# Three-pass u tiles and reused memory in the first mixer of a hybrid diffusion step

## The chip, the cores and the metric

The kernel runs on one core of one Trainium2 chip, in one launch. The metric is the device time of that core in microseconds, the median over several runs. The kernel before takes 1887.03 us (three runs, 1885.57 to 1890.57).

## The reference, cut to what matters

The program is one inference step of two layers over 128 context and 512 latent tokens, 640 in all, with a model width of 1024. Layer 0 mixes with a gated MLP (A) beside a Conformer convolution (B); layer 1 mixes with RWKV-7 and attention; each layer ends in a gated feed-forward part with a short convolution. The mixer of layer 0 is the place of the change:

```python
def mixer_ab(h, w_in, w_out, v_g, v_b, ws, bs, conv_w, conv_b, norm_g):
    z = h @ w_in                                   # 640 x 1024 by 1024 x 2048
    za = jax.nn.gelu(z[..., :2 * A_DIM])
    u, v = za[..., :A_DIM], za[..., A_DIM:]
    v = layernorm(v, v_g, v_b).reshape(bsz, n // CHUNK, CHUNK, A_GROUPS, A_GROUP_DIM)
    v = jnp.einsum('gpq,bnqgc->bnpgc', ws, v) + bs.T[None, None, :, :, None]
    ya = u * v.reshape(bsz, n, A_DIM)
    zb = z[..., 2 * A_DIM:]
    glu = zb[..., :B_DIM] * jax.nn.sigmoid(zb[..., B_DIM:])
    yb = jax.nn.silu(rmsnorm(dwconv(glu, conv_w, conv_b), norm_g))   # 31 taps
    return jnp.concatenate([ya, yb], -1) @ w_out
```

The scale, shift and gate of every layer come from `modulation`: silu of the conditioning vector times a 1024 by 6144 matrix, for both layers 12 products of 1024 by 1024.

## The kernel before

Activations are kept feature-major: 128 features on the partitions, 640 tokens along the row, eight such blocks for a width of 1024. A weight tile covers 128 output features (128 x 1024 numbers, 512 KB). SyncE fetches the tiles into two slots, `wslot[:, 0]` and `wslot[:, 1]`, in turn.

Most products are made of rounded parts. `tile_hi` (ScalarE, L254) copies a weight tile into the rounded type, `tile_lo` (GpSimd, L259) subtracts that from the original, and TensorE sums three products: high by high, high by low, low by high (`product_of_parts`, L220 to L222). Once the low part of a tile is made, its slot can take the next tile. `h_hi` and `h_lo` are the same parts of the activations. The u tiles are an exception: `u_tile` (L725) multiplies the plain float32 tile with plain `h`, 16 matmuls of 128x320 a tile. Plain float32 matmuls appear as two records each in the profile, rounded ones as one.

The first mixer runs in an order that is written out by hand for each engine:

- TensorE (`ab_pe`): eight gate tiles (glu, in three passes); five v tiles (L705, plain float32, from `h` and `vw`); four u tiles; the mix over tokens (`mix`, L737); then the eight tiles of w_out. Between them stand modulation products (`mod_pe`, L366), which use 48 modulation slices of 1 MB, numbered 0 to 47, four slices a turn.
- In the middle of the last u tile, between its halves, stands `sum_of_conv` (L714): it sums the squares of the convolution over the features. It waits for `conv_sum` from VectorE.
- VectorE (`ab_dve`): the gate, the 31 taps of the convolution (L902) for four blocks, the statistics of v, then the sum of the squares that ScalarE has made (L961, L969, L971), then the reciprocal of the root (L525), the normed convolution (L976), ya (L993, L999) and the low parts of y (L987).
- ScalarE (`ab_act`): Gelu of v (L811), squares of the convolution, the root for the v statistics (L841), Gelu of u (L816), then `tile_hi` of the first w_out tile, and **behind it** the root `rs` (`root_act`, L419), Gelu of the last u tile, and the Silus.
- GpSimd (`ab_pool`): low parts of the weight tiles; in `ab_dve` the taps are split so that some of them wait for the low parts of gate tiles 3 to 7 (`after_low_part_of`).
- SyncE (`ab_sp`): one list of transfers in order. Each has a wait of its own in front, and what follows stands behind it. Tile 8 to 11 are the u tiles, tile 12 is the first of w_out. A slice of the modulation goes into one of three slots in turn; it waits until the slice that was there has been used (`mod_used`). Slice 39 and 40 stand ahead of tile 12 in the list.

All of these work in one arena of 38528 numbers per partition. `h` is at 0 to 5119, `h_hi` and `sq` at 5120 to 10239, `h_lo` at 31360, `ycat` and, earlier, `vw` at 20720, `y_hi` at 0, `y_lo` at 10256.

Of the kernel before, what the change touches and what calls it, by code (L numbers as in the profile page):

```python
# [22 lines left out]
P = 128  # L23
# [86 lines left out]
def build(nc, io):  # L110
    ctx = ExitStack()
    with ctx:
# [29 lines left out]
        def region(at, *shape):  # L142
            n = int(np.prod(shape))
            assert at + n <= ARENA, (at, n)
            v = arena[:, at:at + n]
            if len(shape) == 2:
                v = v.rearrange("p (a b) -> p a b", a=shape[0])
            if len(shape) == 3:
                v = v.rearrange("p (a b c) -> p a b c", a=shape[0], b=shape[1])
            return v  # L150
# [150 lines left out]
        vrow = region(26352, AD)  # L301
        bsg = region(26864, 4, P)
        vw = region(20720, KD, AD)
        sg = region(29936, T)
        lnst = region(30576, NT, 6)
        lnmv = region(30606, NT, 2)
# [24 lines left out]
        mod_used, mod_done = sem("mod_used"), sem("mod_done")  # L331
        mrow_ready, mcol_ready = sem("mrow_ready"), sem("mcol_ready")
        mrow = region(29424, 2, 256)
        FIRST_OF_U = 34

        def mod_slot(j):
            if j < FIRST_TILES:
                return region(10240 + 2048 * j if j < FIRST_TILES - 1 else 27376, 2, TURN, 256)
            return region((36480, 27376, 10240 if j < FIRST_OF_U else 7712)[(j - FIRST_TILES) % MOD_RING], 2, TURN, 256)

        def mod_arrival(j):
            if j < FIRST_TILES:
# [6 lines left out]
        def mod_sp(sp, j):  # L349

            if j >= FIRST_TILES:
                before = {8: 0, 9: 8, 10: 1}.get(j, j - MOD_RING + 1)
                if before:
                    sp.wait_ge(mod_used, before)
            sp.dma_start(mod_slot(j), io["mod_w"][j].rearrange("p (k q c) -> p k q c", k=2, q=TURN)).then_inc(mod_arrival(j)[0], 16)

        def mod_pe(pe, *js):
# [272 lines left out]

        def ab_tiles():
            ab["glu"] = stream(io["ab_w"], 0, GLU_TILES, NARROW, split=True)
            ab["u"] = stream(io["ab_w"], GLU_TILES, U_TILES, NARROW)
            ab["out"] = stream(io["w_out"], 0, KD, NARROW, split=True)

        def ab_sp(sp):

            def tile(n):

                if n >= 2:  # L640
                    if n - 2 < GLU_TILES:
                        sp.wait_ge(lo_ready, n - 1)
                    elif n - 2 < GLU_TILES + U_TILES:
                        sp.wait_ge(product, n - 1)
                    else:
                        sp.wait_ge(lo_ready, n - 1 - U_TILES)
                src = io["ab_w"][n] if n < GLU_TILES + U_TILES else io["w_out"][n - GLU_TILES - U_TILES]
                sp.dma_start(wslot[:, n % 2, 0:NARROW], src).then_inc(w_in[n % 2], 16)

            def mod(*js):  # L650
                for j in js:
                    mod_sp(sp, j)

            mod(*range(FIRST_TILES))
            tile(0)
            tile(1)
            for name, dst in (("ws_t", wsT), ("v_rows", vrow), ("bs_rows", bsg)):
                sp.dma_start(dst, io[name]).then_inc(loaded, 16)
            mod(8, 9, 10)
            for n in range(2, GLU_TILES):  # L660
                tile(n)
                mod(2 * n + 7, 2 * n + 8)
                if n == 3:
                    for hh in range(2):
                        ks = slice(KD // 2 * hh, KD // 2 * (hh + 1))
                        sp.dma_start(vw[:, ks, :], io["ab_v"][:, ks, :]).then_inc(v_in, 16)
            tile(8)
            mod(23, 24)
            tile(9)
            mod(*range(25, 37))  # L670
            tile(10)
            mod(37, 38)
            tile(11)
            mod(39, 40)
            tile(12)
            mod(41)
            tile(13)
            mod(42)
            tile(14)
            tile(15)  # L680
            mod(43, 44)
            tile(16)
            mod(45, 46)
            tile(17)
            mod(47)
            tile(18)
            tile(19)

        def ab_pe(pe):
# [19 lines left out]
            def sum_of_conv():  # L709

                pe.wait_ge(vtm_ready, NT)
                pe.wait_ge(conv_sum, 1)
                for hh in range(2):
                    last = nc.tensor.matmul(ps[:, 4 + hh, 0:HALF], ones, sq[:, 0, hh * HALF:(hh + 1) * HALF], start=True, stop=True)  # L714
                last.then_inc(sum_ready, 1)

            def u_tile(n):
                i, s = n // 2, n % 2
                take(pe, ab["u"], i, s)
                w = wslot[:, s, 0:NARROW].rearrange("p (k m) -> p k m", k=KD)  # L720
                for hh in range(2):
                    if n == U_TILES - 1 and hh:
                        sum_of_conv()
                    for k in range(KD):
                        last = nc.tensor.matmul(ps[:, 2 * s + hh, 0:HALF], w[:, k, :], h[:, k, hh * HALF:(hh + 1) * HALF],  # L725
                                                start=(k == 0), stop=(k == KD - 1))
                last.then_inc(product, 1)

            def mix(g):
# [69 lines left out]
        def ab_act(act, st):  # L799
# [19 lines left out]
            def squares_of_conv(pair):  # L819
                act.wait_ge(conv_ready, pair + 1)  # L820
                for k in (2 * pair, 2 * pair + 1):
                    for a, b, v in GROUPS:
                        last = square_act(act, sq[:, k, a:b], conv[:, k, a + PAD * v:b + PAD * v])
                    last.then_inc(sq_ready, 1)

            warm(act, ACT.Sigmoid)
# [7 lines left out]
            warm(act, ACT.Gelu_apprx_tanh)  # L834
            for t in range(NT):
                gelu_of_v(t)
                if t % 2:
                    mod_act(act, 6 + t // 2)
            squares_of_conv(0)
# [1 line left out]
            nc.scalar.activation(lnmv[:, :, 1], lnmv[:, :, 1], ACT.Sqrt, bias=eps_c[:, 0:1]).then_inc(std_ready, 1)  # L841
            warm(act, ACT.Gelu_apprx_tanh)
            gelu_of_u(0)
            mod_act(act, 8)
            gelu_of_u(1)
            squares_of_conv(1)
            gelu_of_u(2)
            tile_hi(act, ab["out"], 0, 0)
# [29 lines left out]
        def ab_dve(dve, st):  # L878
# [79 lines left out]
            st.wait()  # L958
            dve.sem_inc(conv_ready, 1)
            dve.wait_ge(sq_ready, KD + 2)  # L960
            st(nc.vector.tensor_tensor(sq[:, 0, :], sq[:, 0, :], sq[:, 1, :], ALU.add))  # L961
            dve.wait_ge(std_ready, 1)
            st(nc.vector.reciprocal(lnmv[:, :, 1], lnmv[:, :, 1]))
            st.wait()
# [1 line left out]
                nc.vector.tensor_scalar(vtm[:, t, :], vtm[:, t, :], lnmv[:, t, 0:1], lnmv[:, t, 1:2], ALU.subtract,  # L966
                                        ALU.mult).then_inc(vmul_ready, 1)
            dve.wait_ge(sq_ready, KD + KA)
            st(nc.vector.tensor_tensor(sq[:, 2, :], sq[:, 2, :], sq[:, 3, :], ALU.add))  # L969
            st.wait()  # L970
            nc.vector.tensor_tensor(sq[:, 0, :], sq[:, 0, :], sq[:, 2, :], ALU.add).then_inc(conv_sum, 1)  # L971
            mod_dve(dve, st, 8)
            rms_dve(dve, st, 1)
            for k in range(KA):
# [36 lines left out]
        def ab_pool(pool, st):  # L1011
            pool.wait_ge(mod_used, FIRST_TILES)
            pool.memset(glu[:, :, :], 0.0).then_inc(pads_ready, 1)
            parts_pool(pool, ab["glu"], GLU_TILES)
            for s in range(2):
                tile_lo(pool, ab["out"], 0, s)
            last_parts_pool(pool, ab["out"], KD, 0, ffn[0, 0, "up"])
# [2000 lines left out]
```

## Time and profile before

| | |
|---|---|
| median of 3 runs | 1887.03 us |
| the profiled execution | 1891.42 us, its span 1889.4 us |
| PE (TensorE) busy | 1779.5 us, 94% |
| DVE (VectorE) | 1030.6 us, 55% |
| ACT (ScalarE) | 790.4 us, 42% |
| POOL (GpSimd) | 654.3 us, 35% |
| mean granted TensorE clock | 0.977 of full |

Times in the rows are microseconds from the span's start. "L12" is line 12 of the kernel. In a timeline a row in brackets ends with the idle time of the engine before it and what ended that. The clock (PEclk) is the share of 2.4 GHz that was granted. The first mixer's part with which the change deals lies between 127 and 260 us.

### The profile page before, as it was taken

Reading aid. Unit: us, or ns where it says so; the run is one execution under the profiler, and the core shown is the slowest. Engines: PE = TensorE matmul, PEld = TensorE weight load, DVE = VectorE, ACT = ScalarE, POOL = GpSimd, SP = SyncE. Lnnn points to the kernel's source line nnn. Section 1 sums busy time; section 2 is a strip of 40 time slices with the busy share of each in tenths; the row PEclk is TensorE's granted clock in tenths of the full one; section 3 lists DMA queues with packets and bytes.
Section 4 is the critical chain, followed back from the end, with each engine's and each line's share of the span. In section 5 each row is a group of like instructions: output and inputs, shape, how many; then the busy total and the mean of one; then the engine's idle time right before and its main releaser. Section 6 shows DMA issues by size and latency. Waiting matters only on the chain.

```text
span 1889.4 us, 44179 instructions
## 1 busy us (share of the span) xinstructions
PE 1779.5 (94%) x18240; PEld 1621.6 (86%) x18240; DVE 1030.6 (55%) x1826; ACT 790.4 (42%) x1310; POOL 654.3 (35%) x368
## 2 busy tenths in 40 slices
PE   5899899999999999899999798898899999999996
PEld 3775699999999999777888677777799999999996
DVE  4499845444134444894766777685454542144513
ACT  3211434544134543614745445454345552155521
POOL 1310144434334445401111334343544443244442
PEclk7999999999999999989999999999899999999998
DMA  9666532222222222112111000000122222122221
GB/s 366 267 240 232 208 123 76 70 78 88 68 67 74 70 88 69 63 34 70 35 46 63 3 4 4 4 4 4 51 73 72 78 77 81 66 76 69 90 77 56
DMA packets 35347, 159.70 MB, mean 85 GB/s; under 512 B 3936, under 2 KB 4448, under 8 KB 28560
## 3 DMA queue, kind: packets, MB, share of 16 engines
q1 hardware_dynamic: 32832, 152.02, 23.0%
q10 hardware_dynamic: 1872, 3.61, 0.5%
q8 instruction: 106, 1.74, 0.4%
q0 software_dynamic: 512, 2.13, 0.3%
q14 instruction: 25, 0.20, 0.0%
HBM read 154.73 MB, written 3.01 MB: 83 GB/s over the span
## 4 chain that ended last, share of the span: by engine, by line
PE 82%; DVE 8%; issue 4%; ACT 2%; POOL 2%; DMA 1%; SPq 0%; DVEq 0%; PEldq 0%; POOLq 0%; PEld 0%; ACTq 0%
PE ps L220 18%; PE ps L222 18%; PE ps L221 18%; PE ps L2055 4%; PE ps L2000 2%; PE ps L705 2%; PE ps L2090 2%; PE ps L725 2%; PE ps L366 2%; PE ps L1262 1%; DMA arena<-in_mod_w 1%; PE ps L2041 1%; PE ps L1552 1%; PE ps L1554 1%; PE ps L1553 1%
## 5 line engine op out<-in xcount | busy, mean ns | idle before, releaser
L259 POOL TENSOR_TENSOR w_lo<-wslot,w_hi 128x1024 fp32r<-128x1024 f32 x130 | 313.4, 2411 | 676.4 <-ACT w_hi L254 672.8
L220 PE MATMUL ps<-xa_hi,w_hi 128*128 128x322 f32 (+1 forms) x1440 | 446.1, 310 | 0.0
L222 PE MATMUL ps<-xa_hi,w_lo 128*128 128x322 f32 (+1 forms) x1440 | 446.0, 310 | 0.0
L221 PE MATMUL ps<-xa_lo,w_hi 128*128 128x322 f32 (+1 forms) x1440 | 445.0, 309 | 0.0
L254 ACT ACTIVATE w_hi<-wslot 128x1024 fp32r<-128x1024 f32 x130 | 138.0, 1063 | 347.6 <-PE ps L222 289.5
L220 PEld LDWEIGHTS ps<-xa_hi,w_hi 128*128 128x128 f32 x1440 | 271.8, 189 | 0.2
L221 PEld LDWEIGHTS ps<-xa_lo,w_hi 128*128 128x128 f32 x1440 | 271.3, 188 | 0.2
L222 PEld LDWEIGHTS ps<-xa_hi,w_lo 128*128 128x128 f32 x1440 | 271.1, 188 | 0.0
L220 PE MATMUL ps<-hid_hi,d_hi 128*128 128x320 f32 x704 | 218.0, 310 | 3.9 <-POOL hid_lo L1139 3.9
L222 PE MATMUL ps<-hid_hi,d_lo 128*128 128x320 f32 x704 | 216.1, 307 | 0.0
L221 PE MATMUL ps<-hid_lo,d_hi 128*128 128x320 f32 x704 | 215.6, 306 | 0.0
L1111 DVE SCALAR_TENSOR_TENSOR arena<-arena,par 128x641 f32<-128x641 f32 x88 | 101.4, 1153 | 203.7 <-ACT arena L1064 203.7
L612 DVE SCALAR_TENSOR_TENSOR x<-ps,mod,x 128x128 f32 (+1 forms) x144 | 54.5, 433 | 242.8 <-PE ps L222 242.8
L259 POOL TENSOR_TENSOR d_lo<-wslot,d_hi 128x1408 fp32r<-128x1408 f32 x32 | 103.5, 3234 | 139.1 <-ACT d_hi L254 139.1
L2277 ACT ACTIVATE arena<-ps 128x320 f32<-128x320 f32 (+3 forms) x258 | 91.6, 396 | 129.9 <-DVE arena L2466 60.8
L220 PEld LDWEIGHTS ps<-hid_hi,d_hi 128*128 128x128 f32 x704 | 132.1, 188 | 4.9 <-POOL hid_lo L1139 4.9
L221 PEld LDWEIGHTS ps<-hid_lo,d_hi 128*128 128x128 f32 x704 | 132.1, 188 | 0.0
L222 PEld LDWEIGHTS ps<-hid_hi,d_lo 128*128 128x128 f32 x704 | 131.9, 187 | 0.0
L2466 DVE TENSOR_TENSOR arena<-ps,wslot 128x256 f32<-128x256 f32 (+2 forms) x184 | 81.2, 472 | 74.8 <-PE ps L2055 52.4
L254 ACT ACTIVATE d_hi<-wslot 128x1408 fp32r<-128x1408 f32 x32 | 44.3, 1383 | 176.0 <-PE ps L222 175.9
L1139 POOL TENSOR_TENSOR hid_lo<-arena,hid_hi 128x640 f32 (+1 forms) x44 | 58.3, 1324 | 164.8 <-ACT hid_hi L1071 164.8
L902 DVE SCALAR_TENSOR_TENSOR arena<-arena,par 128x655 f32<-128x655 f32 x120 | 103.8, 933 | 16.5 <-POOL w_lo L259 7.7
(240 smaller groups left out, 3447.7 us busy)
## 6 DMA issues: line engine op xcount, KB each, us to landing
arena<-in_mod_w SPq DMA_DIRECT2D x48, 1024.0 KB, 6.9
wslot<-in_ffn_up SPq DMA_DIRECT2D x88, 512.0 KB, 3.4
wslot<-in_ffn_down SPq DMA_DIRECT2D x32, 704.0 KB, 4.1
wslot<-in_cd_w SPq DMA_DIRECT2D x22, 512.0 KB, 3.5
wslot<-in_w_out SPq DMA_DIRECT2D x16, 512.0 KB, 3.6
wslot<-in_ab_w SPq DMA_DIRECT2D x12, 512.0 KB, 8.0
x<-in_x_fm SPq DMA_DIRECT2D x2, 1280.0 KB, 7.5
out_y<-arena ACTq DMA_DIRECT2D x8, 320.0 KB, 2.4
```

Source lines behind the costliest of these rows:

```text
L220: nc.tensor.matmul(out, wh[:, m], hi[:, kk, t], start=(kk == first), stop=False)
L221: nc.tensor.matmul(out, wh[:, m], lo[:, kk, t], start=False, stop=False)
L222: last = nc.tensor.matmul(out, wl[:, m], hi[:, kk, t], start=False, stop=(kk == (k_all - 1 if end is None else end)))
L254: nc.scalar.activation(tile_parts(base, s)[0][:, :], wslot[:, s, 0:tile_cols[base]], ACT.Copy).then_inc(hi_ready, 1)
L259: pool.tensor_tensor(wl[:, :], wslot[:, s, 0:tile_cols[base]], wh[:, :], ALU.subtract).then_inc(lo_ready, 1)
L612: last = nc.vector.scalar_tensor_tensor(out=x[:, i * 2 + s, a:b], in0=cut(s, a, b), scalar=mod[:, i * 2 + (at + s), v:v + 1], in1=x[:, i * ...
L902: st(nc.vector.scalar_tensor_tensor(out=conv[:, k, :], in0=glu[:, k, bass.ds(i + first, CONV)], scalar=par[:, bass.ds(i * KA + (PAR["b_w"] ...
L1111: st(nc.vector.scalar_tensor_tensor(out=yv[:, s, :], in0=up[:, s, 0:FFU - 2], scalar=par[:, bass.ds(i + (cw + s * KF), 1)], in1=yv[:, s, : ...
L1139: pool.tensor_tensor(hid_lo[:, i, :], hid, hid_hi[:, i, :], ALU.subtract).then_inc(hid_parts, 1)
L2055: last = nc.tensor.matmul(single_bank(key)[to, c, :], lhs[at, c + g * HC, :], rhs[at, c + g * HC, :], start=True, stop=True)
L2277: nc.scalar.activation(out, src, f, **how).then_inc(emptied["act"], 1)
L2466: nc.vector.tensor_tensor(out, src, in1, op).then_inc(emptied["dve"], 1)
```

## The change

The four u tiles become split tiles like all others: a high part by ScalarE, a low part by GpSimd, and three passes from `h_hi` and `h_lo` instead of one product of plain float32 from `h`. SyncE fetches tile n when the low part of tile n-2 is ready, for all n. ScalarE makes the high parts behind the Gelus of v tiles 1 and 2 and of u tiles 0 and 1.

Since `h` is not read after the v tiles, slices 34 and 37 go into its memory (at 0, not at 7712), and slice 34 waits for the last v product. `h_hi` is read until the last u product, so the squares of the convolution move from `sq` to `csq`, which lies where `vw` was, and slice 40, the first to go to 7712, waits for the product of the last u tile.

```diff
+        csq = region(20720, KA, T)
...
-        FIRST_OF_U = 34
+        FIRST_OF_U, FIRST_OF_MIX = 34, 40
...
-            return region((36480, 27376, 10240 if j < FIRST_OF_U else 7712)[(j - FIRST_TILES) % MOD_RING], 2, TURN, 256)
+            return region((36480, 27376, 10240 if j < FIRST_OF_U else 0 if j < FIRST_OF_MIX else 7712)[(j - FIRST_TILES) % MOD_RING], 2, TURN, 256)
...
+                if j == FIRST_OF_U:
+                    sp.wait_ge(v_made, NT)
+                if j == FIRST_OF_MIX:
+                    sp.wait_ge(product, 2 * ab["u"] + U_TILES)
...
-            ab["u"] = stream(io["ab_w"], GLU_TILES, U_TILES, NARROW)
+            ab["u"] = stream(io["ab_w"], GLU_TILES, U_TILES, NARROW, split=True)
...
-                    if n - 2 < GLU_TILES:
-                        sp.wait_ge(lo_ready, n - 1)
-                    elif n - 2 < GLU_TILES + U_TILES:
-                        sp.wait_ge(product, n - 1)
-                    else:
-                        sp.wait_ge(lo_ready, n - 1 - U_TILES)
+                    sp.wait_ge(lo_ready, n - 1)
...
             def u_tile(n):
                 i, s = n // 2, n % 2
-                take(pe, ab["u"], i, s)
-                w = wslot[:, s, 0:NARROW].rearrange("p (k m) -> p k m", k=KD)
+                take_parts(pe, ab["u"], i, s)
+                wh, wl = tile_parts(ab["u"], s)
                 for hh in range(2):
                     if n == U_TILES - 1 and hh:
                         sum_of_conv()
+                    t, out = slice(hh * HALF, (hh + 1) * HALF), ps[:, 2 * s + hh, 0:HALF]
                     for k in range(KD):
-                        last = nc.tensor.matmul(ps[:, 2 * s + hh, 0:HALF], w[:, k, :], h[:, k, hh * HALF:(hh + 1) * HALF],
-                                                start=(k == 0), stop=(k == KD - 1))
+                        m = slice(k * P, (k + 1) * P)
+                        nc.tensor.matmul(out, wh[:, m], h_hi[:, k, t], start=(k == 0), stop=False)
+                        nc.tensor.matmul(out, wh[:, m], h_lo[:, k, t], start=False, stop=False)
+                        last = nc.tensor.matmul(out, wl[:, m], h_hi[:, k, t], start=False, stop=(k == KD - 1))
...
             for t in range(NT):
                 gelu_of_v(t)
+                if t in (1, 2):
+                    tile_hi(act, ab["u"], 0, t - 1)
...
             gelu_of_u(0)
+            tile_hi(act, ab["u"], 1, 0)
             mod_act(act, 8)
             gelu_of_u(1)
+            tile_hi(act, ab["u"], 1, 1)
...
             parts_pool(pool, ab["glu"], GLU_TILES)
+            for j in range(U_TILES):
+                tile_lo(pool, ab["u"], j // 2, j % 2)
```

The other lines of the diff write `csq` for `sq` in `sum_of_conv`, `squares_of_conv` and the three additions of VectorE.

## Rows read from the trace of the kernel before

**Rows 1.** The page, part 4: the chain that ended last, by engine.

```profile
PE 82%; DVE 8%; issue 4%; ACT 2%; POOL 2%; DMA 1%; SPq 0%; DVEq 0%; PEldq 0%; POOLq 0%; PEld 0%; ACTq 0%
```

**Rows 2.** Chain of waits, 60 to 260 us: start, us, what.

```profile
173.93 8.81 PE ps L725 x32
195.50 8.81 PE ps L725 x32
209.81 1.09 PE ps L714 x4
211.75 4.17 DVE rs L525
231.40 0.27 PE ps L221
```

**Rows 3.** Timeline, TensorE: start, us, engine, line, operation, tiles, count.

```profile
65.91 0.41 PE L220 MATMUL ps<-h_hi,w_hi 128*128 128x320 f32 x1
72.91 0.31 PE L222 MATMUL ps<-h_hi,w_lo 128*128 128x320 f32 x1
...
216.13 4.73 PE L737 MATMUL ps<-arena 128*128 128x128 f32 x40
```

**Rows 4.** Timeline, VectorE, from the u tiles to the root.

```profile
181.89 21.19 DVE L902 SCALAR_TENSOR_TENSOR arena<-arena,par 128x655 f32<-128x655 f32 x26 [0.56 <-DVE amul L396]
207.33 0.83 DVE L971 TENSOR_TENSOR arena<-arena 128x640 f32<-128x640 f32 x1
```

**Rows 5.** Timelines of GpSimd and VectorE; last: line L902 from 100 to 112 (min/median/max).

```profile
87.28 2.42 POOL L259 TENSOR_TENSOR w_lo<-wslot,w_hi 128x1024 fp32r<-128x1024 f32 x1 [3.84 <-ACT w_hi L254]
87.32 3.07 DVE L902 SCALAR_TENSOR_TENSOR arena<-arena,par 128x655 f32<-128x655 f32 x1 [0.25 <-DVE arena L902]
...
109.58 2.65 POOL L259 TENSOR_TENSOR w_lo<-wslot,w_hi 128x1024 fp32r<-128x1024 f32 x1 [11.67 <-ACT w_hi L254]
209.20 2.36 POOL L259 TENSOR_TENSOR w_lo<-wslot,w_hi 128x1024 fp32r<-128x1024 f32 x1 [96.97 <-ACT w_hi L254]
...
222.72 2.98 DVE L987 TENSOR_TENSOR y_lo<-arena,y_hi 128x640 fp32r<-128x640 f32 x1
...
L902 DVE SCALAR_TENSOR_TENSOR arena<-arena,par x13: 891/895/3058, 99.5 to 109.9; 128x655 f32<-128x655 f32 x13
```

**Rows 6.** Timeline, ScalarE, from the v tiles to the last u tile.

```profile
144.88 0.60 ACT L811 ACTIVATE arena<-ps 128x512 f32<-128x512 f32 x1 [8.55 <-PE ps L705]
...
180.75 0.30 ACT L841 ACTIVATE arena<-arena,eps_c 128x5 f32<-128x5 f32 x1 [5.53 <-DVEq L955]
...
208.06 1.06 ACT L254 ACTIVATE w_hi<-wslot 128x1024 fp32r<-128x1024 f32 x1 [2.76 <-DMA wslot<-in_w_out]
...
210.93 0.79 ACT L419 ACTIVATE rs<-ps,eps_c 128x640 f32<-128x640 f32 x1 [0.29 <-PE ps L714]
...
215.23 0.70 ACT L816 ACTIVATE arena<-ps 128x640 f32<-128x640 f32 x1 [2.00 <-PE ps L725]
```

**Rows 7.** SyncE, then DMA issues near 204, 119, 216.6, 117.8, 195.6 (us to landing).

```profile
204.34 0.33 SPq L648 DMA_DIRECT2D wslot<-in_w_out  x1
...
wslot<-in_w_out SPq DMA_DIRECT2D x1, 512.0 KB, 3.7
wslot<-in_ab_w SPq DMA_DIRECT2D x1, 512.0 KB, 7.5
wslot<-in_w_out SPq DMA_DIRECT2D x1, 512.0 KB, 8.5
arena<-in_mod_w SPq DMA_DIRECT2D x1, 1024.0 KB, 5.0
arena<-in_mod_w SPq DMA_DIRECT2D x1, 1024.0 KB, 11.2
```

**Rows 8.** TensorE after idle time; then a stretch: engines busy, PEclk, DMA, GB/s.

```profile
95.81 3.64 PE L366 MATMUL ps<-arena,cvec 128*32 128x256 f32 x32 [3.96 <-DVEq L399]
...
100.00:102.00 2.00, 2.00 (x12) 2.00 (x11) 2.00 (x4) 0.00 (x0) 0.00 (x0) 0.72 1.08 406
```

More of the change, by code:

```diff
@@ L713, in sum_of_conv @@
                 for hh in range(2):
-                    last = nc.tensor.matmul(ps[:, 4 + hh, 0:HALF], ones, sq[:, 0, hh * HALF:(hh + 1) * HALF], start=True, stop=True)
+                    last = nc.tensor.matmul(ps[:, 4 + hh, 0:HALF], ones, csq[:, 0, hh * HALF:(hh + 1) * HALF], start=True, stop=True)
                 last.then_inc(sum_ready, 1)
@@ L822, in squares_of_conv @@
                     for a, b, v in GROUPS:
-                        last = square_act(act, sq[:, k, a:b], conv[:, k, a + PAD * v:b + PAD * v])
+                        last = square_act(act, csq[:, k, a:b], conv[:, k, a + PAD * v:b + PAD * v])
                     last.then_inc(sq_ready, 1)
@@ L960, in ab_dve @@
             dve.wait_ge(sq_ready, KD + 2)
-            st(nc.vector.tensor_tensor(sq[:, 0, :], sq[:, 0, :], sq[:, 1, :], ALU.add))
+            st(nc.vector.tensor_tensor(csq[:, 0, :], csq[:, 0, :], csq[:, 1, :], ALU.add))
             dve.wait_ge(std_ready, 1)
@@ L968, in ab_dve @@
             dve.wait_ge(sq_ready, KD + KA)
-            st(nc.vector.tensor_tensor(sq[:, 2, :], sq[:, 2, :], sq[:, 3, :], ALU.add))
+            st(nc.vector.tensor_tensor(csq[:, 2, :], csq[:, 2, :], csq[:, 3, :], ALU.add))
             st.wait()
-            nc.vector.tensor_tensor(sq[:, 0, :], sq[:, 0, :], sq[:, 2, :], ALU.add).then_inc(conv_sum, 1)
+            nc.vector.tensor_tensor(csq[:, 0, :], csq[:, 0, :], csq[:, 2, :], ALU.add).then_inc(conv_sum, 1)
             mod_dve(dve, st, 8)
```

## The prediction

> **What bounds the kernel now.** I read the page first, and on it the chain that ended last: 82% of it is TensorE's matmuls [rows 1]. After the first mixer the following stages start from what it delivers, so whatever this stretch gains or loses should reach the end nearly whole. Next I read the chain of waits around the edit [rows 2]. There the end hangs on the last u tile only up to the small matmul that sums the convolution's squares (L714, 209.81). From there it passes to ScalarE's root (L419), VectorE's reciprocal (L525), and VectorE's work on ycat, until TensorE's matmuls are the chain again (231.40). So the end of that root decides this stretch. Call it R; it is 211.72 now (210.93 plus 0.79).
>
> Then I read the timelines of VectorE, GpSimd, ScalarE and SyncE. VectorE runs the convolution's taps (L902) back to back through the u tiles, to 203.08 (181.89 plus 21.19), and has the sum of squares ready at 208.16 (207.33 plus 0.83) [rows 4]. TensorE arrives at L714 at 209.81, so VectorE is only 1.65 us early now. GpSimd has no work between its last low part of a gate tile and 209.20, 97 us in which it waits [rows 5]. ScalarE takes the high part of the first w_out tile (L254) at 208.06, ahead of the root on the same queue [rows 6].
>
> **1. The u tiles in three passes.** One u tile takes 8.81 us now (L725, 16 plain matmuls, two records each). A gate tile of the same shape in three passes has its first matmul at 65.91 and its 48th at 72.91, so with that one's own 0.15 it takes 7.15 us, 0.146 a matmul and a little at the start [rows 3]. Removed: 4 x 8.81 = 35.2 us. Added: 4 x 7.15 = 28.6 us. TensorE is 6.6 us ahead if nothing stops it. The parts of h (h_hi, h_lo) exist already and stay until the u products end, so they cost nothing. L714 stands behind 3.5 u tiles: TensorE reaches it at 209.8 - 3.5 x 1.66 = 204.0.
>
> **2. The parts of the u weights.** Four high parts on ScalarE (1.06 us each, L254) are placed behind copies and Gelus where ScalarE waits for TensorE anyway; they cost nothing. Four low parts on GpSimd (2.4 us each, L259) look free, as GpSimd idles. They are not, because of what they do to VectorE [rows 5]. A tap takes 0.90 us; the one that runs when a low part starts at 87.28 takes 3.07, among 13 taps around the low part of 109.58 the longest takes 3.06 and the median 0.895, and a y_lo of 222.72, beside a low part too, takes 2.98. So a low part of 2.4 us holds VectorE for 2.17 us. By when they become possible, all four new ones fall on the taps: the first behind the Gelu of v tile 1 (144.88, plus 0.6 for it and 1.1 for L254: 146.6), the second one v tile later, near 156. The third comes behind the Gelu of u tile 0, and that behind ScalarE's square root for the v statistics, which waits for VectorE: 180.75 now, 185.1 with two low parts' delay, then some 2.5 for table and Gelu and 1.1 for L254, so near 189. The fourth follows u tile 1, near 192 [rows 6]. TensorE comes to u tile 2 at 195.50 - 3.3 = 192.2 [rows 2], when its low part has just ended; a us or two more would vanish in the wait told next. Cost: 4 x 2.17 = 8.7 us of VectorE. Bounds: 0 if GpSimd fits between taps, 4 x 2.65 = 10.6 if VectorE stands still for the longest low part seen near taps. I take 8.7, since all three such meetings in the rows show it. VectorE has no slack in which this disappears: its taps end at 211.8, the sum of squares is ready at 208.16 + 8.7 = 216.8. TensorE has been there since 204.0: it idles 13 us, and the 6.6 us of part 1 are lost in it.
>
> The page "SBUF — State Buffer" of the Trainium skill, section "SBUF: two separate sides", says that the port pair is locked for a whole instruction by whoever starts first, and the other stands still. Read the other way round, the taps could equally hold GpSimd off. Then this part would cost VectorE nothing (rival B has that time, from rows). The 3.06 us tap amid back-to-back taps speaks for the direction that hurts.
>
> **3. TensorE's clock.** After 3.96 us of idle it resumed at 95.81 at 1.2 GHz, half of 2.4: 100 to 102 was granted a mean of 0.72, which is half clock for 1.1 us and full for 0.9. So it ran slowly for 5.3 us [rows 8]. After 13 us of idle I let the first 5.3 us be slow too: the sum of squares takes 2.2 instead of 1.09, then 3.1 us of matmuls at 0.27 each (as at 231.40 [rows 2]) make half of the 24 left, and the others at 0.146 take 1.8. The last u product is done at 216.8 + 7.1 = 223.9, against 215.2 now [rows 6]. Bounds: 221.5 at full clock, 225.4 at half.
>
> **4. The modulation slots and SyncE.** Slice 34 now waits for the last v product (some 172, two microseconds before u tile 0 begins at 173.93 [rows 2]) and is used after that tile, at 181.1. A megabyte lands in 5.0 us, in the worst row in 11.2 [rows 7]: in time, or 2 us late with 13 us of idle ahead. Nothing. The weights of u tiles 2 and 3 are fetched when the low parts of tiles 0 and 1 are done, earlier than now: nothing. Slice 40 is the costly one. It waits for the product of all four u tiles, and SyncE's list has tile 12, the first of w_out, **behind** it. Now tile 12 is issued at 204.34, when u tile 2 is done, and lands 3.7 us later [rows 7]. After the change slice 40 is issued at 224.0 and tile 12 behind it, an issue of 0.33 later: 224.4, with 1 MB ahead and slice 41 and tile 13 right behind. Landing: 3.7 us alone, 7.5 behind two slices (the tile issued at 119), 8.5 behind one (at 216.6); the slowest megabyte took 11.2 [rows 7]. I take 7.5, from the row with slices in front and a landing free of other weight tiles (bounds 3.7 and 11.2). It lands at 231.9.
>
> The page "DMA: Bandwidth & Descriptors" of the Trainium skill, section "Queues, rings and completion order", says that each engine consumes a queue's descriptors in ring order, so what is issued behind tile 12 would not delay it. By that only slice 40 counts: 5.0 us for it, and half a megabyte more at the 406 GB/s of 100 to 102 [rows 8], 1.3 us, land tile 12 at 230.3, and the sum would be 1.6 us lower. The row of 8.5, also with one slice just ahead, speaks for more.
>
> **5. What hangs on tile 12.** ScalarE executes in order, and L254 on tile 12 stands ahead of the root. The sum of squares is there at 219, but ScalarE waits until 231.9. From 208.06 to 211.72 it takes 3.66 us now, of which 0.29 is waiting for L714: 3.4 for the high part, a table load with its small activation, and the root [rows 6]. R becomes 231.9 + 3.4 = 235.3, that is 23.6 later than 211.72.
>
> Behind R the order is as before: reciprocal 4.17, ycat, low parts. The last u Gelu and mixes 1 to 3 wait for ScalarE and now come after R. The 40 records of L737 take 4.7 us [rows 3], so 30 take 7.1 at half clock, from R + 2.2 to R + 9.3; VectorE needs the last of them at its first y_lo, 222.72 now, or R + 11.0 [rows 5]. So they are covered; without the cover it would be up to 2 us. The low part of tile 12 ends with R, where it ended before it: 0.1 at most. Nothing of the shift is given back: from 231.40 on, 19.7 us after R, TensorE itself is the chain [rows 2].
>
> **Sum**, as differences in R. L714 starts 216.8 - 209.8 = 7.0 later; from there to the end of the u tiles takes 7.1 instead of 5.4, +1.7; from that end R comes 11.4 after, where it now comes 3.5 before, +14.9. Together +23.6. The 6.6 of part 1 isn't in it, since the wait for VectorE swallows it. The profiled execution took 1891.4 (span 1889.4) and would take 1915.0. The median of the runs is 1887.0, 4.4 below, so I forecast 1887.0 + 23.6 = **1910.6 us**.
>
> **Rivals.**
> B: the low parts slip between the taps and VectorE keeps its time. For it: a low part near taps took 2.65 instead of 2.4, so GpSimd can wait too. Against it: every meeting in rows 5. Then L714 starts at 208.2, after 4.2 us of idle, the u tiles end at 215.3, and R is 11.4 later, 226.7, +15.0: 1902.0 (2.5 less at full clock, 1899.5).
> C: tile 12 lands in time and only VectorE's delay counts. It needs a SyncE not held by slice 40, against which the list speaks. R = 216.8 + 2.2 + 0.8 = 219.8, +8.1: 1895.1.
> D, the other side: TensorE's own time sets the end. The mechanism is part 1 alone, its place L725, its price -6.6 us: 1880.4. It decides from the point at which the sum of squares is ready by 204.0 and tile 12 there by then. For it: up to 209.81 the chain here is mostly L725 [rows 2]. Against it: 208.16 in rows 4 even without one low part, by which only 1.6 us could be kept (R 210.1, 1885.4).
>
> **Chances.** The forecast, with both delays: 0.72; by the bounds of landing and clock its own range is 1904 to 1916. B: 0.15. C: 0.06. D: 0.02 in full, 0.04 with only the 1.6 us kept; 0.01 for a case not named. A difference under 0.3% (5.7 us) can't be told from none. Slower 0.94, same 0.04, faster 0.02. The range is 1899, which takes in B, to 1917, with the upper bound of the low parts (1.9) or of the landing (3.7) and the clock (1.5) in it.
>
> **What would show it.** Part 2: four L259 of 2.4 us between 146 and 195, each with one tap of 3.07; taps of 0.90 alone would make B true. Then a wait of TensorE of some 13 us before the sum of squares and half clock behind it. Parts 4 and 5: the first w_out issue behind the last u product, ScalarE's L254 waiting some 18 us for that DMA, and R near 235. Part 1: matmuls of the u tiles 0.146 us apart. The prediction is wrong if the root isn't behind that DMA, or if the next stage takes up slack that rows 2 don't show.

## The result and the profile after

The changed kernel takes 1908.34 us (median of 4, 1906.66 to 1910.68), against 1888.0 for the kernel before in the same comparison (4 runs, 1885.57 to 1890.57). The ratio is 1.0111, with a 95% interval of 1.0095 to 1.0126: 20 us slower. The forecast was 1910.6. The direction and both delays were right. The time was forecast 2.3 us too large, the difference 3.3 us (23.6 against 20.3); the median of the kernel before stands 1.0 higher here than the 1887.03 from which the forecast started. The profiled execution took 1910.68, its span is 1908.8, against 1889.4: 19.4 more.

The page after, parts 1 and 4. TensorE is busy for the same time, but has 5 points less of the chain [rows 1]:

```profile
PE 1779.9 (93%) x18304; PEld 1632.6 (86%) x18304; DVE 1034.4 (54%) x1826; ACT 794.1 (42%) x1314; POOL 669.0 (35%) x372
...
PE 77%; DVE 10%; issue 6%; ACT 3%; DMA 2%; POOL 2%; DVEq 1%; SPq 0%; PEldq 0%; POOLq 0%; PEld 0%; ACTq 0%
```

The chain of waits in the same stretch (start, us, what), to be laid beside [rows 2]:

```profile
212.92 2.47 PE ps L714 x4
219.78 6.36 DMA wslot<-in_w_out
226.17 1.06 ACT w_hi L254
...
228.64 0.79 ACT rs L424
229.45 4.16 DVE rs L530
```

The last tap ends at 207.70, and TensorE sums the squares at 212.92 instead of 209.81. Then a DMA is in the chain, which was not there before: tile 12, issued at 219.78. ScalarE's L254 follows at 226.17 and the root ends at 229.42 (228.64 plus 0.78 in ScalarE's timeline). So R is 229.4, against 211.7: 17.7 later.

The two profiles don't run abreast up to the change, though. ScalarE's Gelu of v tile 1, which follows TensorE at once and stands ahead of everything that was changed, starts at 144.88 before [rows 6] and here at

```profile
143.84 0.60 ACT L814 ACTIVATE arena<-ps 128x512 f32<-128x512 f32 x1 [8.55 <-PE ps L705]
```

Counted from there, R comes 18.7 later.

VectorE and GpSimd (timelines), for [rows 4] and [rows 5]. L909 is the tap, the line that was L902:

```profile
143.80 14.36 DVE L909 SCALAR_TENSOR_TENSOR arena<-arena,par 128x655 f32<-128x655 f32 x15 [0.55 <-DVE mod L394]
158.86 11.13 DVE L909 SCALAR_TENSOR_TENSOR arena<-arena,par 128x655 f32<-128x655 f32 x12 [0.55 <-DVE mod L394]
182.19 25.51 DVE L909 SCALAR_TENSOR_TENSOR arena<-arena,par 128x655 f32<-128x655 f32 x26 [0.56 <-DVE amul L401]
211.95 0.82 DVE L978 TENSOR_TENSOR arena<-arena 128x640 f32<-128x640 f32 x1
...
145.46 3.07 POOL L259 TENSOR_TENSOR w_lo<-wslot,w_hi 128x1024 fp32r<-128x1024 f32 x1 [35.03 <-ACT w_hi L254]
154.39 5.97 POOL L259 TENSOR_TENSOR w_lo<-wslot,w_hi 128x1024 fp32r<-128x1024 f32 x1 [5.87 <-ACT w_hi L254]
185.22 2.58 POOL L259 TENSOR_TENSOR w_lo<-wslot,w_hi 128x1024 fp32r<-128x1024 f32 x1 [24.85 <-ACT w_hi L254]
192.39 2.44 POOL L259 TENSOR_TENSOR w_lo<-wslot,w_hi 128x1024 fp32r<-128x1024 f32 x1 [4.59 <-ACT w_hi L254]
```

The same groups of 15, 12 and 26 taps took 12.27, 9.83 and 21.19 us before; they take 14.36, 11.13 and 25.51. Four low parts cost VectorE 2.09 + 1.30 + 4.32 = 7.7 us. One of the low parts took 5.97 us instead of 2.4: there GpSimd was held as well. In the profiles of a_tile12_first and a_repaired (below), which have the same taps and low parts, the three groups take the same times to 0.01 us.

TensorE before and behind the wait, in the timeline, and the clock in the table of stretches (busy and count of TensorE, weight loads, VectorE, ScalarE, GpSimd, then granted clock, DMA share, GB/s):

```profile
202.94 0.31 PE L729 MATMUL ps<-h_hi,w_lo 128*128 128x320 f32 x1
...
212.92 2.47 PE L714 MATMUL ps<-arena,const 128*128 128x320 f32 x4 [9.67 <-DVE arena L978]
```

```profile
204.00:208.00 4.00, 0.00 (x0) 0.00 (x0) 3.85 (x6) 0.21 (x1) 0.00 (x0) 0.75 0.00 0
...
212.00:216.00 4.00, 3.08 (x8) 2.33 (x9) 0.92 (x3) 0.00 (x0) 0.00 (x0) 0.50 0.00 0
216.00:218.00 2.00, 2.00 (x15) 2.00 (x14) 0.00 (x0) 0.00 (x0) 0.00 (x0) 0.95 0.00 0
```

The first half of the last u tile ends at 203.25. TensorE idles for 9.67 us; the granted clock drops to half meanwhile and is full again soon after 216, some 3.3 us behind the start of L714.

SyncE and ScalarE (timelines; the 29.24 us of SyncE is the wait between slice 39 and slice 40), for [rows 6] and [rows 7], and the landing of tile 12:

```profile
190.50 29.24 SPq L360 DMA_DIRECT2D arena<-in_mod_w  x2
219.78 0.43 SPq L648 DMA_DIRECT2D wslot<-in_w_out  x1
```

```profile
226.17 1.06 ACT L254 ACTIVATE w_hi<-wslot 128x1024 fp32r<-128x1024 f32 x1 [16.24 <-DMA wslot<-in_w_out]
```

```profile
wslot<-in_w_out SPq DMA_DIRECT2D x1, 512.0 KB, 6.4
```

ScalarE has waited 16.24 us for tile 12.

### The profile page after: what moved, and what is told of

It reads as the page before. It is cut to its first block, busy times and chain, and to the rows that moved or that the text cites. A ratio compares the mean times of both kernels' runs of the same rounds, so it can differ in the third digit from the quotient of the medians.

```text
span 1908.8 us, 44321 instructions
## 1 busy us (share of the span) xinstructions
PE 1779.9 (93%) x18304; PEld 1632.6 (86%) x18304; DVE 1034.4 (54%) x1826; ACT 794.1 (42%) x1314; POOL 669.0 (35%) x372
## 4 chain that ended last, share of the span: by engine, by line
PE 77%; DVE 10%; issue 6%; ACT 3%; DMA 2%; POOL 2%; DVEq 1%; SPq 0%; PEldq 0%; POOLq 0%; PEld 0%; ACTq 0%
PE ps L220 18%; PE ps L222 18%; PE ps L221 18%; PE ps L2064 4%; PE ps L2009 2%; PE ps L2099 2%; DVE arena L909 2%; PE ps L1271 1%; DMA arena<-in_mod_w 1%; PE ps L2050 1%; PE ps L1561 1%; PE ps L1562 1%; PE ps L1563 1%; PE ps L2030 1%; PE ps L1620 1%
## 5 line engine op out<-in xcount | busy, mean ns | idle before, releaser
L259 POOL TENSOR_TENSOR w_lo<-wslot,w_hi 128x1024 fp32r<-128x1024 f32 x134 | 327.1, 2441 | 682.7 <-ACT w_hi L254 680.2
L254 ACT ACTIVATE w_hi<-wslot 128x1024 fp32r<-128x1024 f32 x134 | 142.3, 1062 | 362.0 <-PE ps L222 290.9
L909 DVE SCALAR_TENSOR_TENSOR arena<-arena,par 128x655 f32<-128x655 f32 x120 | 109.4, 978 | 18.1 <-POOL w_lo L259 10.0
L254 ACT ACTIVATE d_hi<-wslot 128x1408 fp32r<-128x1408 f32 x32 | 44.3, 1383 | 176.0 <-PE ps L222 175.9
```

The source lines that it names most:

```text
L254: nc.scalar.activation(tile_parts(base, s)[0][:, :], wslot[:, s, 0:tile_cols[base]], ACT.Copy).then_inc(hi_ready, 1)
L259: pool.tensor_tensor(wl[:, :], wslot[:, s, 0:tile_cols[base]], wh[:, :], ALU.subtract).then_inc(lo_ready, 1)
L909: st(nc.vector.scalar_tensor_tensor(out=conv[:, k, :], in0=glu[:, k, bass.ds(i + first, CONV)], scalar=par[:, bass.ds(i * KA + (PAR["b_w"] ...
```

## The experiments

All were timed beside the kernel before. Its median was 1890.8 to 1891.8 us in these comparisons and 1888.0 in that of the change, so a run is read by its ratio. 0.001 is 1.9 us.

| run | ratio to the kernel before | R in its profile (before 211.7) | R later than before, both counted from the Gelu of v tile 1 |
|---|---|---|---|
| the change | 1.0111 (1.0095 to 1.0126) | 229.4 | 18.7 |
| a_tile12_first | 1.0040 (1.0029 to 1.0052) | 219.6 | 7.6 |
| a_small_low | 1.0085 (1.0049 to 1.0120) | 229.9 | 19.3 |
| b_four_subtracts | 1.0036 (1.0023 to 1.0048) | 216.0 | 5.5 |
| b_slice40_waits | 1.0064 (1.0047 to 1.0081) | 223.4 | 13.0 |
| a_no_low | 1.0058 (1.0042 to 1.0073) | 223.6 | 11.6 |
| a_tile12_no_low | 1.0001 (0.9989 to 1.0014) | 211.8 | 1.6 |
| b_four_memsets | 1.0000 (0.9988 to 1.0012) | 210.3 | 0.0 |
| c_sum_early | 0.9995 (0.9986 to 1.0004) | 209.7 | -2.7 |
| a_repaired | 1.0017 (1.0008 to 1.0026) | 215.9 | 3.8 |
| d_two_tiles | 1.0014 (1.0003 to 1.0025) | 209.9 | -1.7 |

The last column takes out that a whole profile can be up to 1.5 us off at the v tiles, in code that no run touches. The ratios come from several executions, R from one.

The theory: the loss has two causes, low parts that hold VectorE (the "lock" below) and slice 40 that holds tile 12 (the "queue"). The rivals name one of the two alone, or the reused memory.

### The queue taken away: a_tile12_first

```diff
-            mod(39, 40)
-            tile(12)
-            mod(41)
+            mod(39)
+            tile(12)
+            mod(40)
+            mod(41)
```

> The changed kernel with tile 12 ahead of slice 40 in SyncE's list; all else stays. Theory (two delays: low parts hold VectorE, slice 40 holds tile 12): tile 12 lands long before it is needed, ScalarE's root follows the sum of squares (212.9 to 215.4 in the changed kernel's profile), R goes from 229.4 to about 216.2, the time from 1908 to about 1895. Rival 1 (VectorE alone is the cause, the slice only fills its wait): no change, 1908. Rival 2 (the reused memory or the slices at other places slow the transfers): still about 1905 or more.

Measured: 1.0040, or + 7.6 us, where 1895 of 1888 would be + 7. The move of one transfer past another takes away 13 of the 20 us; rivals 1 and 2 fall. The order on ScalarE has a part in this delay too, since the root stands behind the high part of tile 12; a run with that order alone turned round was not made. VectorE's last addition, GpSimd's low part of tile 12, and ScalarE's root (timelines):

```profile
213.32 2.85 DVE L979 TENSOR_TENSOR arena<-arena 128x640 f32<-128x640 f32 x1
...
212.32 3.17 POOL L259 TENSOR_TENSOR w_lo<-wslot,w_hi 128x1024 fp32r<-128x1024 f32 x1 [15.31 <-ACT w_hi L254]
...
218.82 0.79 ACT L424 ACTIVATE rs<-ps,eps_c 128x640 f32<-128x640 f32 x1 [5.07 <-PE ps L715]
```

The root now waits for TensorE's sum, not for a DMA. R is 219.6, where 216.2 was expected: 2.0 us because tile 12 comes so early that its low part meets the last addition of squares, 2.85 us instead of 0.82, and 1.4 because this profile is that much later at the Gelu of v tile 1 already.

### The queue alone, put into the kernel before: b_slice40_waits

```diff
+                if j == 40:
+                    sp.wait_ge(product, GLU_TILES + U_TILES)
```

> The kernel before, with nothing but the added wait: slice 40 is fetched only when the product of the last u tile is done, ahead of tile 12 as in the changed kernel. Theory: tile 12 is issued at 215.6 instead of 204.3, lands near 222, ScalarE's root ends near 225.4 instead of 211.7: 1888 + 13.7 = about 1901.5. With the run of four subtractions the two causes add up to about the whole loss of 20. Rival (ScalarE's root does not hang on tile 12, or SyncE's list is not held): 1888.

Measured: 1.0064, + 12.1 us, where + 13.7 was expected. SyncE's wait, tile 12's issue and ScalarE's wait for it:

```profile
193.37 20.92 SPq L357 DMA_DIRECT2D arena<-in_mod_w  x2
214.34 0.43 SPq L650 DMA_DIRECT2D wslot<-in_w_out  x1
...
220.15 1.06 ACT L254 ACTIVATE w_hi<-wslot 128x1024 fp32r<-128x1024 f32 x1 [16.43 <-DMA wslot<-in_w_out]
```

The mechanism is the same as in the change, without any of its other parts.

### The lock alone, put into the kernel before: b_four_subtracts

```diff
+            act.wait_ge(extra, 4)
             tile_hi(act, ab["out"], 0, 0)
...
+            for j in range(4):
+                pool.wait_ge(*((vtm_ready, j + 2) if j < 2 else (product, GLU_TILES + j - 1)))
...
+                pool.tensor_tensor(w_lo[j % 2][:, :], w_hi[j % 2][:, :], w_hi[j % 2][:, :], ALU.subtract).then_inc(extra, 1)
```

> The kernel before, with four more GpSimd subtractions of 128x1024 (a high part minus itself, the result unused) released when v tiles 1 and 2 and u tiles 0 and 1 are done, where the changed kernel makes its low parts. Theory: the taps lose 7 to 9 us, the sum of squares comes at 215 to 217 instead of 208.2, TensorE waits 5 to 7 us for it and comes back at half clock: 1888 + 7 to 9 = 1895 to 1897. Rival (TensorE's own time decides, VectorE has slack): 1888, no change.

Measured: 1.0036, + 6.8 us, just under the 7 to 9 expected. VectorE's last 26 taps and its normalizing of v (2.37 us in the kernel before), the second and the fourth subtraction, and TensorE's sum:

```profile
181.18 22.83 DVE L904 SCALAR_TENSOR_TENSOR arena<-arena,par 128x655 f32<-128x655 f32 x26 [0.56 <-DVE amul L397]
...
206.58 4.41 DVE L968 TENSOR_SCALAR arena<-arena 128x512 f32<-128x512 f32 x5
...
153.30 6.07 POOL L1023 TENSOR_TENSOR w_lo<-w_hi 128x1024 fp32r<-128x1024 f32 x1 [6.94 <-ACT arena L812]
...
192.31 13.45 POOL L1023 TENSOR_TENSOR w_lo<-w_hi 128x1024 fp32r<-128x1024 f32 x1 [8.48 <-PE ps L726]
...
212.73 0.87 PE L715 MATMUL ps<-arena,const 128*128 128x320 f32 x1 [4.10 <-DVE arena L973]
```

The lock alone costs 6.8, the queue alone 12.1. Together that is 18.9 of the 20.9 that 1.0111 makes. The blocking goes both ways: the fourth subtraction took 13.45 us, the second 6.07, and the 26 taps lost 1.64 us in all instead of 4.32. The fourth ended only behind the taps. VectorE lost 7.7 us here as in the change, but at other places: 1.68 and 0.85 in the two earlier groups of taps, 1.64 here, 1.46 in the addition behind the taps beside the fourth subtraction, and 2.04 in the normalizing of v beside the low part of tile 12 at 207.91, a meeting that the change doesn't have. That the two prices add up so well is in part luck.

### Small low parts: a_small_low

```diff
-                tile_lo(pool, ab["u"], j // 2, j % 2)
+                pool.wait_ge(hi_ready, 2 * split_pairs[ab["u"]] + j + 1)
+                pool.tensor_tensor(w_lo[j % 2][:, 0:8], wslot[:, j % 2, 0:8], w_hi[j % 2][:, 0:8], ALU.subtract).then_inc(lo_ready, 1)
```

> The changed kernel with the low parts of the four u tiles made for 8 of 1024 columns only, so part of the subtraction is left out; TensorE's passes, the waits and SyncE's list stay. Theory: VectorE gets back the 7.7 us that it lost beside the four low parts, the sum of squares is ready near 206 to 208, everything behind it moves by 5 to 8 us: 1900 to 1903. SyncE's wait and so most of the loss stay. Rival (GpSimd slips between the taps, VectorE loses nothing to it): no change, 1908.

Measured: 1.0085, + 16 us, with a wide spread (1900.7 to 1916.4), where 1900 to 1903 was expected: a miss. In the profiled execution it is as slow as the change. VectorE lost nothing (26 taps in 21.20 us); GpSimd did (timelines of GpSimd and TensorE):

```profile
185.04 15.79 POOL L1024 TENSOR_TENSOR w_lo<-wslot,w_hi 128x8 fp32r<-128x8 f32 x2 [28.27 <-ACT w_hi L254]
...
200.73 0.63 PE L727 MATMUL ps<-h_hi,w_hi 128*128 128x320 f32 x1 [9.43 <-POOL w_lo L1024]
```

The row of 15.79 holds two subtractions. By the view of line L1024 (durations 195 to 15636 ns, the last start at 200.6), the third took 15.64 us, to the end of the taps (200.62), and the fourth 0.2 behind it. TensorE waited 9.43 for the third. So the experiment replaced one wait by another and could not tell what it was made for. It did show that the taps can starve GpSimd. What rival B of the prediction takes for granted, that VectorE keeps its time, can happen; here its result is a wait of TensorE, not a gain.

### No low parts: a_no_low and a_tile12_no_low

```diff
-                tile_lo(pool, ab["u"], j // 2, j % 2)
+                pool.wait_ge(hi_ready, 2 * split_pairs[ab["u"]] + j + 1)
+                pool.sem_inc(lo_ready, 1)
```

(a_tile12_no_low has the edit of a_tile12_first too.)

> The changed kernel without any work on GpSimd for the four u tiles: the low part is left out, only its signal is given, so that TensorE's third pass reads old data. The run with 8 columns showed GpSimd held off for 15.8 us by the taps and TensorE waiting 9.4 us for it, so it could not tell what the low parts cost VectorE. Theory: with no GpSimd work the taps lose nothing, the sum of squares is ready at 205 to 208, the u tiles end 5 to 6 us later than that, tile 12 lands behind slice 40 as before, R near 222 to 224: before + 11 to 12.5 us. Rival (the low parts cost nothing): like the changed kernel, before + 20.

> Both causes taken away from the changed kernel: tile 12 ahead of slice 40, and no GpSimd work for the u tiles (low part left out, signal only). Three passes, high parts, the reused memory and its waits stay. Theory: nothing is left of the loss; the sum of squares is bound by VectorE at 205 to 208, TensorE is there at 204, so before - 1 to - 4 us, not the full - 6.6 of the shorter products. Rival (the reused memory or the slice waits cost by themselves): before + 3 or more.

Measured: a_no_low 1.0058, + 11.0 us, at the lower edge of what was expected. Its 26 taps are back at 21.20, TensorE waits only 1.95 us for the sum, and ScalarE still waits for tile 12:

```profile
180.04 21.20 DVE L909 SCALAR_TENSOR_TENSOR arena<-arena,par 128x655 f32<-128x655 f32 x26 [0.56 <-DVE amul L401]
...
206.47 1.51 PE L714 MATMUL ps<-arena,const 128*128 128x320 f32 x4 [1.95 <-DVE arena L978]
...
220.32 1.06 ACT L254 ACTIVATE w_hi<-wslot 128x1024 fp32r<-128x1024 f32 x1 [16.84 <-DMA wslot<-in_w_out]
```

So the lock is worth 6.8 us put in and 9.9 taken out (20.9 less 11.0), the queue 12.1 put in and 13.4 taken out.

a_tile12_no_low: 1.0001, no loss. That clears the rest of the change, the memory, the slices and the high parts, to within 2.6 us, taken together with whatever the shorter products gain. It isn't faster, though, where 1 to 4 us were expected. VectorE's last addition, TensorE's sum, ScalarE's root:

```profile
205.50 2.85 DVE L979 TENSOR_TENSOR arena<-arena 128x640 f32<-128x640 f32 x1
...
208.49 0.87 PE L715 MATMUL ps<-arena,const 128*128 128x320 f32 x1 [5.68 <-DVE arena L979]
...
211.00 0.79 ACT L424 ACTIVATE rs<-ps,eps_c 128x640 f32<-128x640 f32 x1 [5.07 <-PE ps L715]
```

The low part of tile 12 meets the last addition again (2.85), TensorE has idled 5.68 us and comes back at half clock, where its sum takes 2.47 instead of 1.24. R is 211.8, and counted from the Gelu of v tile 1 even 1.6 later than before. That doesn't reach the end: ScalarE's last table load behind the first mixer comes only 0.1 later by the same count (299.31 with the Gelu at 143.39, 300.70 with it at 144.88).

### What kind of access blocks: b_four_memsets

The edit, laid beside b_four_subtracts:

```diff
-                pool.tensor_tensor(w_lo[j % 2][:, :], w_hi[j % 2][:, :], w_hi[j % 2][:, :], ALU.subtract).then_inc(extra, 1)
+                pool.memset(wslot[:, j % 2, DEEP:DEEP + 2 * NARROW], 0.0).then_inc(extra, 1)
```

> The kernel before with four GpSimd memsets of 128x2048 (about 1.8 us each) at the places of the four subtractions of b_four_subtracts. A memset writes and reads nothing from memory. Theory A (the two engines block each other when GpSimd reads while VectorE reads two operands): taps stay at 0.90, no change against before. Theory B (any GpSimd access holds VectorE): taps beside them take about 2.5, before + 4 to 6 us, as with the subtractions (+6).

Measured: 1.0000. The taps and a memset among them:

```profile
178.88 21.19 DVE L904 SCALAR_TENSOR_TENSOR arena<-arena,par 128x655 f32<-128x655 f32 x26 [0.56 <-DVE amul L397]
...
192.04 1.81 POOL L1023 MEMSET wslot<- 128x2048 f32 x1 [8.87 <-PE ps L726]
```

26 taps at 21.19 us, memsets at 1.81, neither touched by the other. The page "SBUF — State Buffer" of the Trainium skill, section "SBUF: two separate sides", says that a VectorE instruction with two inputs in SBUF contends only with a GpSimd one that reads SBUF; these two runs agree (subtractions + 6.8 us, memsets + 0). They don't tell why L968, a TENSOR_SCALAR with one input, was held beside a low part as well (4.41 us in b_four_subtracts).

### Toward a version that beats both: c_sum_early, a_repaired, d_two_tiles

c_sum_early is the kernel before with this; on VectorE the normalizing of v moves behind the sum of the squares as well:

```diff
-                    if n == U_TILES - 1 and hh:
-                        sum_of_conv()
                     for k in range(KD):
+                        if n == U_TILES - 1 and not hh and k == 3:
+                            sum_of_conv()
...
-            tile_hi(act, ab["out"], 0, 0)
             root_act(act, 1, KA, 0)
+            tile_hi(act, ab["out"], 0, 0)
```

> The kernel before (plain u tiles), with what decides R moved forward: VectorE adds the squares before it normalizes v (2.4 us less ahead of the sum), TensorE sums them after three of the eight blocks of the last u tile's first half (206.9 instead of 209.8), and ScalarE takes the root ahead of tile 12's high part. Theory: R is decided by this chain alone, so R goes from 211.7 to about 208.9: 2 to 3 us faster, 0.1 to 0.16%. Rival (something behind, the w_out low part on GpSimd or the mix, takes up the gain): no change.

Measured: 0.9995 (0.9986 to 1.0004), not told from no change; the rival holds. ScalarE's root and VectorE's first work on the mix:

```profile
208.89 0.79 ACT L419 ACTIVATE rs<-ps,eps_c 128x640 f32<-128x640 f32 x1 [1.67 <-PE ps L714]
...
219.40 0.89 DVE L993 SCALAR_TENSOR_TENSOR arena<-ps,par,arena 128x640 f32<-128x640 f32 x1 [2.19 <-PE ps L737]
```

R is 2 us earlier, but VectorE then waits 2.19 for the mix. The mix needs the last Gelu of u, and that needs the last u tile, which came no earlier. VectorE begins on the mix 7.45 us behind R in the kernel before, without a wait (219.17 - 211.72). Here it could not begin before 219.40, so any R below 211.95 gains nothing; counted from the Gelu of v tile 1 (145.54 here) that is only 0.4 us below R of the kernel before. There TensorE's own u tiles begin to decide.

a_repaired is a_tile12_first with VectorE's sum and ScalarE's root moved forward in the same way.

> The changed kernel with tile 12 ahead of slice 40, VectorE's sum of the squares ahead of its normalizing of v, and ScalarE's root ahead of tile 12's high part. Theory: in a_tile12_first one addition of squares took 2.85 instead of 0.82, beside the low part of tile 12, and 2.5 us of v work lay ahead; both go, R comes 4 us earlier than there (219.6 to about 215.7). It stays before + 3 to + 5 us, since the taps still lose 7.7 us to the four low parts. Rival (R no longer decides, the mix or the w_out tiles do): no better than a_tile12_first, before + 7.6.

Measured: 1.0017, + 3.2 us, as expected (3 to 5). The last addition (0.83 again) and the reciprocal behind the root:

```profile
211.59 0.83 DVE L973 TENSOR_TENSOR arena<-arena 128x640 f32<-128x640 f32 x1
...
215.90 4.15 DVE L530 RECIPROCAL rs<-rs 128x640 f32<-128x640 f32 x1 [0.83 <-ACT rs L424]
```

d_two_tiles splits only u tiles 0 and 1, lets slice 40 wait for u tile 1 alone and takes c_sum_early's order. Of its edit:

```diff
+            ab["u"] = stream(io["ab_w"], GLU_TILES, 2, NARROW, split=True)
+            ab["u_plain"] = stream(io["ab_w"], GLU_TILES + 2, 2, NARROW)
...
-            return region((36480, 27376, 10240 if j < FIRST_OF_U else 0 if j < FIRST_OF_MIX else 7712)[(j - FIRST_TILES) % MOD_RING], 2, TURN, 256)
+            return region((36480, 27376, 10240 if j < FIRST_OF_U else 23280 if j < FIRST_OF_MIX else 7712)[(j - FIRST_TILES) % MOD_RING], 2, TURN, 256)
```

> Only u tiles 0 and 1 from rounded parts, tiles 2 and 3 plain float32; squares in csq; slices 34 and 37 in the second half of the free v weights; slice 40 waits only for u tile 1; VectorE's sum and ScalarE's root early as in c_sum_early. Theory: the taps lose 3.4 us beside two low parts (2.1 and 1.3, as in the changed kernel), the sum of squares is ready near 208.4; TensorE's u tiles end 1.5 to 3.3 us earlier than before, so the mix, which took up the gain of c_sum_early, is earlier too: before - 1 to - 2 us, under 0.1%. Rival (the collision with the low parts costs more than the shorter products give): before + 1 or more.

Measured: 1.0014, + 2.6 us: a miss. Why stays open. In its profile the first mixer is as expected: the last table load of ScalarE behind it (L415) comes at 299.57, against 300.70 in the kernel before and 318.38 in the change.

```profile
210.44 4.15 DVE L530 RECIPROCAL rs<-rs 128x640 f32<-128x640 f32 x1
...
299.57 1.28 ACT L415 ACT_TABLE_LOAD   x1
```

```profile
300.70 1.28 ACT L410 ACT_TABLE_LOAD   x1
```

```profile
318.38 1.28 ACT L415 ACT_TABLE_LOAD   x1
```

The rest of the program then took 5.5 us longer than in the kernel before, for which nothing in the edit gives a reason. Over all the profiles the rest behind that table load took 1588.7 to 1594.2 us, so a single profile can't settle 2.6 us. Where the 5.5 arise can be told, by laying VectorE's instructions of each profile beside those of the kernel before, one by one. From the table load to 794 us the distance is constant to 0.15 us in all eleven profiles. Between 794 and 1360 us, in layer 1, it changes, by -0.2 to + 3.5 us in ten of them and by + 4.8 in this one. Behind 1360 it moves by at most 0.6 more. The code there is the same in all, so the scatter is not the edit's; that the largest value fell to d_two_tiles may be chance, or not. No version beat the kernel before.

## Why the prediction was right, point by point

**The mechanism.** Both delays of parts 2 and 4 were as foretold, and each is shown twice: taken out of the change (a_no_low, a_tile12_first) and put alone into the kernel before (b_four_subtracts, b_slice40_waits). Without both, the loss is gone. Rivals B, C and D fall with the profile after: the taps are longer, the root waits for tile 12, and R is later. The forecast was 23.6 in R; it became 17.7, or 18.7 counted from the Gelu of v tile 1. So R came 5.9 below its forecast, and that the time came within 2.3 us is in part luck. Behind the mixer 1.7 us were added, in the scatter told above (span + 19.4); 0.9 lies between the one profile and the medians (+ 20.3); and the kernel before had a median 1.0 higher. None of the three was forecast. The terms that were too large:

**Part 2, VectorE: L714 came at 212.9, not 216.8 (3.9 too much).** The low parts cost 7.7, not 8.7: 2.1 to 2.2 in three meetings, but 1.30 in the one where GpSimd was held too. The bigger piece was a wrong starting point. The group of 15 taps began at 143.80, against 146.91 in the kernel before, 3.1 us earlier. Of these, 1.0 is the whole program, TensorE too (143.84 against 144.88). The other 2.1 are VectorE's own: its group began 2.0 us behind the Gelu of v tile 1 before and at the same moment with it after. In the profile before two low parts of the gate tiles happened to meet VectorE, at 95.77 and at 109.58 [rows 5]; in the changed kernel's they did not. The first of these, in the timeline of the kernel before and in that of the changed one:

```profile
95.77 2.49 DVE L893 TENSOR_SCALAR arena<-arena,par 128x655 f32<-128x655 f32 x1 [0.16 <-DVE mod L389]
```

```profile
94.63 0.65 DVE L900 TENSOR_SCALAR arena<-arena,par 128x655 f32<-128x655 f32 x1 [0.16 <-DVE mod L394]
```

So VectorE had 2.1 us more in hand, in code that the change doesn't touch. The group of 15 taps begins within 0.05 us of that Gelu in 8 of the 12 profiles, among them b_four_subtracts, b_slice40_waits and c_sum_early, whose code is up to there that of the kernel before. In b_slice40_waits the sum of squares is ready at 204.76 and TensorE comes at 208.33, so VectorE is 3.6 us early. "VectorE is only 1.65 us early" was a fact of one execution, and it was taken for one of the kernel.

**Part 3, the clock (0.8 too much).** The half clock held for 3.3 us behind the idle time, not for 5.3: from L714 to the end of the u tiles took 6.3, not 7.1. At the same place in four other profiles it held for 3.4 to 5.1, so this term can't be had to better than a microsecond.

**Parts 4 and 5, tile 12 (1.2 too much).** It landed in 6.4 us, not 7.5, and ScalarE took 3.25 from there to R. The prediction's other sum, by the ring order of the page "DMA: Bandwidth & Descriptors" of the Trainium skill, section "Queues, rings and completion order", had tile 12 1.6 us earlier than the forecast, at 5.9 behind its issue; the measured 6.4 lies nearer to that than to the 7.5 taken.

**Part 1.** The 48 matmuls of a u tile are 0.147 us apart in the profile after, as said, and the 6.6 us were swallowed by the wait for VectorE.

**Behind R.** The 17.7 of R arrive undiminished at the table load (318.38 - 300.70 = 17.7) and stand unchanged up to 794 us, so "nothing is given back" held. The span is 19.4 longer; the other 1.7 lies behind that, 1.3 of it between 794 and 1360 us, within the scatter named above. The cover of the mix held: its last three parts waited 9.93 us for ScalarE's Gelu and cost nothing more.

## What to carry to other kernels

When an engine's work gets shorter, ask first which engine the next joint waits for: here VectorE had the sum of squares ready only 1.7 us ahead of TensorE in one profile and 3.6 in another, so most of the 6.6 us could not be kept even without the low parts, and a_tile12_no_low kept nothing that can be measured. One profile gives that slack for one execution; take several. Give work to an idle engine only after asking what it shares with the one that decides. And a new wait in a hand-ordered queue costs what stands behind it: the wait for reused memory was placed ahead of a weight tile that had nothing to do with it, and that was 13 of the 20 us, for the place of one line.

## What the runs showed of the hardware

- GpSimd and VectorE can block each other in either direction. A subtraction of 128x1024 took 2.4 us alone and cost a group of taps 1.3 to 2.2 us. Others were themselves stretched to 5.97, 6.07 and 13.45 us, and one of 128x8 took 15.64 us, until the taps had ended. I had expected only VectorE to lose.
- Which of the two loses can differ between executions of the same code: ahead of the change VectorE was 2.0 us late in the profile before, 1.7 in a_tile12_no_low, and on time in eight others. The meetings of the change itself came out the same in three profiles (14.36, 11.13 and 25.51 us for the groups of taps). Whether the spread of 16 us in a_small_low has this cause is not shown; only one of its executions was profiled.
- Memsets of GpSimd among the taps cost neither engine anything.
- How long TensorE's half clock held behind idle time did not follow the length of the idle time. At the sum of squares it was 3.3 us of work behind 9.67 us idle (the change), 5.1 behind 7.95 (a_repaired), 4.6 behind 11.68 (a_tile12_first), 3.9 behind 5.68 (a_tile12_no_low) and 3.4 behind 4.10 (b_four_subtracts). Behind 1.95 us idle (a_no_low) the clock fell too, to half from 207.5 to 210.9, a microsecond after the work had begun again at 206.47.
